# Small tiles, key sums and loads in a new order, and three of eight modulation rows on TensorE, in a hybrid pooling and DeltaNet block

**Profiler page.** The page is one execution under the profiler, slowest core; times in us unless marked ns, Lnnn a source line. Parts: engine busy times, 40 slices in busy tenths (PEclk is TensorE's granted clock), DMA queues, the critical chain, the costliest instruction groups (busy, mean ns, idle before and its releaser), DMA issues.

```text
span 647.1 us, 14960 instructions; the slowest of 8 cores (632.3 to 647.1 us)
## 1 busy us (share of the span) xinstructions
PE 540.3 (84%) x6055; PEld 419.4 (65%) x6055; DVE 386.1 (60%) x641; ACT 212.4 (33%) x304; POOL 238.1 (37%) x137
## 2 busy tenths in 40 slices
PE   0766887998999999498779989989878669999983
PEld 0344657887888788386548667676657237877772
DVE  0688737667755687576556537547424446975642
ACT  1533422232322123115140151141044016665750
POOL 7354243321223446158081070040006400736582
PEclk9999797796899899889997999999879788999998
DMA  8958323344434255813000000000245355599920
GB/s 237 332 167 235 94 66 110 118 131 130 133 129 128 100 198 192 237 31 104 4 4 3 4 4 4 4 2 5 76 188 196 138 218 202 204 351 329 370 105 32
DMA packets 18232, 85.98 MB, mean 133 GB/s; under 512 B 2100, under 2 KB 2804, under 8 KB 12916
## 3 DMA queue, kind: packets, MB, share of 16 engines
q1 hardware_dynamic: 17312, 83.70, 38.5%
q10 hardware_dynamic: 628, 1.25, 0.8%
q0 software_dynamic: 224, 0.08, 0.2%
HBM read 84.49 MB, written 0.52 MB: 131 GB/s over the span
## 4 chain that ended last, share of the span: by engine, by line
PE 55%; DVE 15%; issue 10%; ACT 7%; DMA 7%; POOL 4%; ACTq 0%; DVEq 0%; SPq 0%; POOLq 0%
PE ps L1531 15%; PE ps L1713 7%; PE ps L1668 7%; PE ps L1459 5%; PE ps L1875 4%; PE ps L1566 4%; DVE ps L1004 4%; DMA w_raw<-w_in 3%; DMA g_raw<-w_gu 2%; POOL d_lo L717 2%; PE ps L1574 2%; PE ps L1834 2%; PE ps L1895 2%; ACT Um L897 2%; PE ps L1674 2%
## 5 line engine op out<-in xcount | busy, mean ns | idle before, releaser
L636 POOL TENSOR_TENSOR w_lo<-w_raw,w_hi 128x1024 fp32r<-128x1024 f32 x26 | 66.5, 2559 | 124.1 <-ACT w_hi L768 123.9
L717 POOL TENSOR_TENSOR d_lo<-d_raw,d_hi 128x2048 fp32r<-128x2048 f32 x11 | 56.8, 5168 | 113.1 <-ACT d_hi L866 113.1
L1459 PE MATMUL ps<-ones,tri 128*128 128x512 bf16 x222 | 61.3, 398 | 15.8 <-ACT xsq L763 6.9
L768 ACT ACTIVATE w_hi<-w_raw 128x1024 fp32r<-128x1024 f32 x26 | 27.4, 1057 | 136.4 <-DMA w_raw<-w_in 136.4
L1409 DVE TENSOR_TENSOR g_lo<-g_raw,g_hi 128x2048 fp32r<-128x2048 f32 x20 | 57.6, 2906 | 19.3 <-ACT g_hi L861 19.3
L1531 PE MATMUL ps<-hn_hi,w_lo 128*128 128x512 f32 x160 | 55.0, 427 | 8.6 <-POOL w_lo L636 8.6
L1531 PE MATMUL ps<-hn_lo,w_hi 128*128 128x512 f32 x160 | 52.6, 412 | 0.0
L1531 PE MATMUL ps<-hn_hi,w_hi 128*128 128x512 f32 x160 | 51.5, 404 | 0.0
L1115 DVE SCALAR_TENSOR_TENSOR ada_acc<-ada_w,cols,ada_acc 128x1024 f32<-128x1024 f32 x28 | 45.0, 1607 | 8.4 <-DMA ada_w<-w_ada 5.9
L1049 DVE SCALAR_TENSOR_TENSOR acc<-ps,cols,acc 128x1023 f32<-128x1023 f32 (+2 forms) x36 | 46.1, 1281 | 4.1 <-DVE acc L1049 0.5
L885 ACT ACTIVATE Xq<-ps 128x192 f32<-128x192 f32 x40 | 13.2, 331 | 102.6 <-PE ps L1713 102.6
(11 more groups left out here) (255 smaller groups left out, 1169.7 us busy)
## 6 DMA issues: line engine op xcount, KB each, us to landing
g_raw<-w_gu SPq DMA_DIRECT2D x22, 1024.0 KB, 10.4
ada_w<-w_ada SPq DMA_DIRECT2D x32, 512.0 KB, 6.4
w_raw<-w_in SPq DMA_DIRECT2D x26, 512.0 KB, 4.7
d_raw<-w_down SPq DMA_DIRECT2D x11, 1024.0 KB, 7.3
ada_mw<-w_adam SPq DMA_DIRECT2D x8, 1024.0 KB, 11.4
hn_f<-x_t SPq DMA_DIRECT2D x8, 512.0 KB, 10.5
wo<-w_out SPq DMA_DIRECT2D x1, 4096.0 KB, 15.0
gate_m<-b_ada ACTq DMA_DIRECT2D x1, 512.0 KB, 5.5
```

The costliest lines, as they stand in the source:

```text
L636: g.tensor_tensor(w_lo[t % WS][:, :, :], w_raw[t % WS][:, :, :], w_hi[t % WS][:, :, :].bitcast(F32), ALU.subtract).then_inc(s_wlo, 1)
L717: g.tensor_tensor(d_lo[j % DS][:, :, :], d_raw[j % DS][:, :, :], d_hi[j % DS][:, :, :].bitcast(F32), ALU.subtract).then_inc(s_dlo, 1)
L768: a.activation(w_hi[t % WS][:, :, :], w_raw[t % WS][:, :, :], ACT.Copy).then_inc(s_whi, 1)
L1459: t_.matmul(ps[:, b, :], tri[:, :].bitcast(BF16)[:, 0:P], ones[:, :].bitcast(BF16).unsqueeze(1).to_broadcast([P, 2, 2 * P]), start=True, s ...
```

**Old kernel.**

| what | value |
|---|---|
| time, median of 3 (range) | 653.93 us (652.92 to 664.92) |
| profiled execution, its own time | 648.69 us |
| its span, slowest core (all cores) | 647.1 us (632.3 to 647.1) |
| busy: PE / PEld / DVE / ACT / POOL | 540.3 / 419.4 / 386.1 / 212.4 / 238.1 us |
| HBM traffic | 84.49 MB read, 131 GB/s over the span |

**Reference program.**

```python
mod = silu(c) @ w_ada + b_ada                        # c: (1, 1024), w_ada: (1024, 6144)
sh_m, sc_m, gt_m, sh_f, sc_f, gt_f = split(mod, 6)
hn = rms_norm(h, norm_mix_gain) * (1 + sc_m) + sh_m
u, qkv, z, b, a = split(hn @ w_in, splits)           # 256 | 3*768 | 768 | 6 | 6 columns
y_pool = pool_mixer(u, w_pool, pool_scale)
q, k, v = split(silu(causal_conv4(qkv)), 3)          # q and k then l2-normalised
y_gdn = chunk_gated_delta_rule(q, k, v, g(a), beta(b)) # then rms norm and silu(z) gate
h = h + gt_m * (concat(y_pool, y_gdn) @ w_out)
h = h + gt_f * (swiglu(modulate(rms_norm(h), sh_f, sc_f) @ w_gate_up) @ w_down)
return rms_norm(h, norm_final_gain)
```

**Patch.**

`mixer_rows` multiplies rows 5 to 7 of each modulation block on TensorE: the stationary operand `c_pad[:, r, :]` is 128 x 128, zero but for its first column, which holds c, so the product lands in PSUM row 0 with zeros below; VectorE adds its five rows on top. Of the blocks' PSUM, two banks take turns. The small items are spread anew: q1 moves behind kv 2, nothing stands behind kv 1, and z2 to z5 stand behind kv 11. `key_norms(n - 2)`, `gate_half` and `ffn_columns(0)` move into the middle of later kv items on TensorE, and `kk(0)` (first products of the delta rule), `ffn_columns(1)` and `decay_args(1)` move in front. SyncE issues the weight loads of the items up to the next kv item before the `ada` loads. ScalarE squares x before it takes the silu of c.

```diff
+MD = 5
-SMALL_AFTER = [[("q", 0), ("q", 1)], [("q", 2)], [("u", 0)], [("u", 1)], [("q", 3)], [("q", 4)],
-               [("q", 5)], [("z", 0)], [("z", 1)], [("z", 2)], [("z", 3)], [("z", 4), ("z", 5)]]
+SMALL_AFTER = [[("q", 0)], [], [("q", 1)], [("u", 0)], [("u", 1)], [("q", 2)], [("q", 3)], [("q", 4)],
+               [("q", 5)], [("z", 0)], [("z", 1)], [("z", 2), ("z", 3), ("z", 4), ("z", 5)]]
...
# SyncE
-            for n in range(1, NKV):
-                while t < NS and t <= AT[("kv", min(n + 1, NKV - 1))]:
+            for n in range(NKV):
+                done = AT[("kv", max(n + 1, 2))] if n + 1 < NKV else NS
+                while t < NS and t - WS < done:
                     w_load(t)
                     t += 1
-                for i in range(ADA_PIECES[n]):
+                while q < 4 * KT and q - AW < sum(ADA_PIECES[:n + 1]):
                     ada_load(q)
                     q += 1
-                    if i == 0 and t < NS and STREAM[t][0] != "kv" and n < NKV - 1:
-                        w_load(t)
-                        t += 1
...
# GpSimd
+            g.memset(c_pad[:, :, :], 0.0).then_inc(s_cpad, 1)
...
-            pool.wait_ge(s_proj, used(("kv", NKV - 1)))
+            pool.wait_ge(s_proj, NS - 2)
             decay_weights(0)
...
# ScalarE: the squares of x in front of the silu of c
+            for k in range(KT):
+                act.wait_ge(s_x[k], 16)
+                a.activation(xsq[k][:, :], hn_f[:, k, :], ACT.Square).then_inc(s_xsq, 1)
             act.wait_ge(s_cols, 1)
             a.activation(cols[:, CT_C:CT_C + KT], cols[:, CT_C:CT_C + KT], ACT.Silu)
...
# VectorE, mixer_block
+                dve.wait_ge(s_mpart, j + 1)
+                part = ps[:, 4 + j % 2, 0:MC]
+                for r in range(MD):
+                    dst = ada_macc[j % 2][:, :] if r == MD - 1 else part
+                    if r:
+                        dve.wait_ge(s_macc, MD * j + r)
+                    v.scalar_tensor_tensor(out=dst, in0=ada_mw[j % AM][:, r, :],
+                                           scalar=cols[:, CT_C + r:CT_C + r + 1], in1=part,
+                                           op0=ALU.mult, op1=ALU.add).then_inc(s_macc, 1)
...
             dve.wait_ge(s_cs, 1)
+            dve.wait_ge(s_cpad, 1)
+            v.tensor_copy(c_pad[:, :, 0:1],
+                          cols[:, CT_C + MD:CT_C + KT].unsqueeze(2)).then_inc(s_cpad, 1)
...
# VectorE, the loop over kv items: kv_conv(n) now stands before gate_half and ffn_columns
...
# TensorE
             def mixer_sums(j):
-                pe.wait_ge(s_macc, KT * (j + 1))
-                if j:
-                    pe.wait_ge(s_mod, j)
+                pe.wait_ge(s_macc, MD * (j + 1))
...
+            def mixer_rows(j):
+                pe.wait_ge(s_adam[j % AM], 16 * (j // AM + 1))
+                pe.wait_ge(s_cpad, 2)
+                if j >= 2:
+                    pe.wait_ge(s_mod, j - 1)
+                for r in range(MD, KT):
+                    last = t_.matmul(ps[:, 4 + j % 2, 0:MC], c_pad[:, r - MD, :],
+                                     ada_mw[j % AM][:, r, :], start=(r == MD), stop=(r == KT - 1))
+                last.then_inc(s_mpart, 1)
+
+            mixer_rows(0)
+            mixer_rows(1)
             mixer_sums(0)
             keep_clock(0, 10)
+            mixer_rows(2)
+            mixer_sums(1)
             pe.wait_ge(s_hhi, 1)
             keep_clock(1, 6)
             for k in range(KT):
-                if k + 1 < KT:
-                    mixer_sums(k + 1)
+                if k + 3 < KT:
+                    mixer_rows(k + 3)
+                if k + 2 < KT:
+                    mixer_sums(k + 2)
...
# TensorE, window_project
                 for k in range(KT):
+                    if n in (4, 7) and k in (1, 5):
+                        gate_half(2 * (n // 3 - 1) + k // 4)
+                    if n == 10 and k == 2:
+                        ffn_columns(0)
+                    if n <= HEADS + 1 and k == KT - 1:
+                        key_norms(n - 2)
...
# TensorE, the loop over kv items
-                if n in (3, 6):
-                    gate_half(2 * (n // 3 - 1))
-                if n == 9:
-                    ffn_columns(0)
-                if 1 <= n <= HEADS:
-                    key_norms(n - 1)
...
-                if n == NKV - 1:
-                    ffn_columns(1)
                 for item in SMALL_AFTER[n]:
                     small_project(item)
                     if item == SMALLS[-2]:
                         decay_args(0)
+                        ffn_columns(1)
+                        kk(0)
...
                 for cc in pair:
-                    kk(cc)
-                    if cc == 0:
+                    if cc == 1:
                         decay_args(1)
+                    if cc:
+                        kk(cc)
```

More of the change, by code:

```diff
@@ L210, in build_program @@
     bm1 = at("bm1", ACC0 + 2 * KB, [KT])
+    c_pad = at("c_pad", ACC0 + 3 * KB, [KT - MD, P])
     AW = 3
@@ L343, in build_program @@
         s_mcols = sem("mixer_columns_summed")
+        s_cpad = sem("c_columns_padded")
+        s_mpart = sem("mixer_rows_multiplied")
         s_mod = sem("mixer_columns_ready")
@@ L483, in ada_mixer_load @@
                 if j >= AM:
-                    sy.wait_ge(s_macc, KT * (j - AM + 1))
+                    sy.wait_ge(s_macc, MD * (j - AM + 1))
                 sy.dma_start(ada_mw[j % AM][:, :, :].rearrange("p r n -> p (r n)"),
@@ L512, in _ @@
             q, t = ADA_PIECES[0], WS
-            for n in range(1, NKV):
-                while t < NS and t <= AT[("kv", min(n + 1, NKV - 1))]:
+            for n in range(NKV):
+                done = AT[("kv", max(n + 1, 2))] if n + 1 < NKV else NS
+                while t < NS and t - WS < done:
                     w_load(t)
                     t += 1
-                for i in range(ADA_PIECES[n]):
+                while q < 4 * KT and q - AW < sum(ADA_PIECES[:n + 1]):
                     ada_load(q)
                     q += 1
-                    if i == 0 and t < NS and STREAM[t][0] != "kv" and n < NKV - 1:
-                        w_load(t)
-                        t += 1
-            for t in range(t, NS):
-                w_load(t)
             sy.wait_ge(s_rowp, 6)
@@ L760, in _ @@
                          ACT.Silu).then_inc(s_cs, 1)
-            for k in range(KT):
-                act.wait_ge(s_x[k], 16)
-                a.activation(xsq[k][:, :], hn_f[:, k, :], ACT.Square).then_inc(s_xsq, 1)
             def w_hi_copy(t):
@@ L779, in _ @@
                 if k == 5:
-                    act.wait_ge(s_macc, KT * 6)
+                    act.wait_ge(s_macc, MD * 6)
                     for m, row in ((2, gate_m), (5, gate_f)):
@@ L995, in mixer_block @@
                 dve.wait_ge(s_adam[j % AM], 16 * (j // AM + 1))
[L996 to L1007, removed]
+                dve.wait_ge(s_mpart, j + 1)
[7 more added lines that the diff above has]
+                                           op0=ALU.mult, op1=ALU.add).then_inc(s_macc, 1)
             def mixer_columns(j):
                 dve.wait_ge(s_mcols, j + 1)
-                v.tensor_scalar(gcol[:, j:j + 1], ps[:, 5, 0:1], bm1[:, j:j + 1],
+                v.tensor_scalar(gcol[:, j:j + 1], ps[:, 4 + j % 2, 0:1], bm1[:, j:j + 1],
                                 cols[:, CT_GAIN + j:CT_GAIN + j + 1], ALU.add, ALU.mult)
-                v.tensor_scalar(mcol[:, j:j + 1], ps[:, 5, 1:2], cols[:, CT_B + j:CT_B + j + 1],
+                v.tensor_scalar(mcol[:, j:j + 1], ps[:, 4 + j % 2, 1:2], cols[:, CT_B + j:CT_B + j + 1],
                                 None, ALU.add).then_inc(s_mod, 1)
@@ L1163, in _ @@
                                     ALU.add).then_inc(s_ssk, 1)
+                kv_conv(n)
                 if n in (3, 6):
@@ L1167, in _ @@
                     ffn_columns(0)
-                kv_conv(n)
                 for kind, i in SMALL_AFTER[n]:
@@ L1485, in mixer_sums @@
             def mixer_sums(j):
-                pe.wait_ge(s_macc, KT * (j + 1))
-                if j:
-                    pe.wait_ge(s_mod, j)
+                pe.wait_ge(s_macc, MD * (j + 1))
                 for n in range(2):
-                    last = t_.matmul(ps[:, 5, n:n + 1], ada_macc[j % 2][:, n * P:(n + 1) * P],
+                    last = t_.matmul(ps[:, 4 + j % 2, n:n + 1], ada_macc[j % 2][:, n * P:(n + 1) * P],
                                      ones[:, 0:1], start=True, stop=True)
                 last.then_inc(s_mcols, 1)
+            def mixer_rows(j):
[9 more added lines that the diff above has]
+            mixer_rows(1)
             mixer_sums(0)
             keep_clock(0, 10)
+            mixer_rows(2)
+            mixer_sums(1)
             pe.wait_ge(s_hhi, 1)
@@ L1524, in window_project @@
             def window_project(item, bank):
-                t = AT[item]
+                t, n = AT[item], item[1]
                 pe.wait_ge(s_wlo, t + 1)
                 for k in range(KT):
```

(20 more changed lines are left out.)

**Estimate beforehand.** VectorE was taken to bound 29 to 84 us, the limit then passing to TensorE, and TensorE 84 to 300 us. Gains of 3 + 8.6 + 3.9 + 4 + 2.7 = 22 us, less 2 for new waits, gave 634 us, between 621 and 647.

**Outcome.** Run time went down by 3.6%.

The changed kernel takes 629.8 us (median of 4) where the one before took 652.9 and 653.9 us: a ratio of 0.9636, interval 0.9608 to 0.9664. The ratio leaves out the slow executions: one of the changed kernel (649.0 us, with cores 6 and 7 at a granted clock of 0.89 and 0.88) and two of the kernel before (664.9 and 667.5 us). So between 17 and 24 us came off. The profiled execution took 629.4 us with a span of 626.7 us (core 2).

What follows compares the result with a forecast made beforehand.

Steps and rivals of the forecast that it cites:

- The limit of the modulation stage passes from VectorE to TensorE at little gain: Modulation stage, 29 to 84 us: TensorE becomes the limit at 5 to 6.3 us a block, counted as 3 us gained.
- A falling clock in the first stage: First stage: TensorE's granted clock falls, a block takes 8 us, stage ends 16 us later, kernel stays at about 649 us.
- Block 0 starts 4 us later: Start of the modulation stage: block 0 begins some 4 us later, since it now waits for TensorE.
- the squares start 1 to 2 us sooner: First stage: the squares of x start 1 to 2 us sooner.
- From 84 to 300 us TensorE's idle time lies on the path: From 84 to 300 us: TensorE is the limit, and what it idles lies on the path.
- the new queue order removes the 8.6 us wait for low weights: 84 to 300 us: a weight load queued behind ada loads causes the wait; new queue order removes it, 8.6 us.
- z2 and z3 behind the last kv item fill a wait of 2.7 us: Behind the last kv item: z2 and z3 fill the wait for its convolution, 2.7 us.
- The key sums cost a wait of 3.9 us: 84 to 300 us: the wait for squared keys goes, since the sums move to later items, 3.9 us.
- about 4 us of low clock in the b/a stage: The b/a stage, at a clock of 0.82, gets back an estimated 4 us as TensorE stays busy.
- the sum of 22 us: Whole kernel: 3 + 8.6 + 3.9 + 4 + 2.7 = 22 us gained, before 2 us off for new waits.

**Why the prediction was right in its total, and wrong in its parts.**

The gain has two main causes of about the same size. First, in the modulation stage a block takes 4.50 us instead of 5.98, since three of its eight rows moved from VectorE to TensorE, and the stage ends 10.8 us sooner (75.8 against 86.6 us). Put alone into the kernel before, with the squares of x ahead of the silu, this gave 640.3 us beside 650.5, a ratio of 0.9854, and the delta rule's chain opened 13.8 us earlier (282.8 against 296.6 us). Second, the new order of small items, key sums and loads keeps TensorE's clock up: from the end of the modulation stage to the opening of the delta rule the same matmuls keep TensorE busy for 187.1 us at a granted clock of 0.94, where they took 194.8 us at 0.89, while its waiting stays nearly the same (13.2 against 14.3 us). The new order alone gave 640.5 us, 0.9893 (interval 0.9803 to 0.9982), the delta rule opening 10.6 us earlier, with 183.4 us busy at 0.96 and 14.4 us idle. Predicted were 634 us within 621 to 647; 629.8 us came.

- *The limit of the modulation stage passes from VectorE to TensorE at little gain, 5 to 6.3 us a block, 3 us for the stage.* The limit passed as forecast, but the size was wrong: a block took 4.50 us, and seven steps of 1.48 us less make 10.4 of the 10.8 us. The three fp32 products of 256 columns took 1.29 us (estimated 1.3 to 2.6), the sums 0.34 (0.7), the key products 2.87 (2.99). The estimate started from the mean of 859 ns that a recorded pass of 512 columns had before. That mean misleads twice. Here are those eight passes, and then the 48 passes of the new rows (shortest, median and longest in ns):

```profile
L1594 PE MATMUL ps<-ada_acc,ones x8: 591/864/1160, 148.3 to 212.2; 128*128 128x512 f32 x8
L1498 PE MATMUL ps<-ada_mw,c_pad x48: 377/379/382, 29.9 to 61.8; 128*128 128x256 f32 x48
```

  Half of the eight passes ran at the lower clock, at some 1100 ns, and half at full clock, at some 600. And a pass's record runs on into the next pass: at full clock two of them start 0.43 us apart (0.94 us at a clock of 0.50), and the passes of 256 columns, recorded with 379 ns, follow each other in 0.215 us, six of them in 1.29 us. That this is the low end of the estimate is luck: it was reached with half the passes at twice their price.
- *A falling clock in the first stage is the strongest way to not faster.* It did not come. With the new first stage the clock of this stage is 0.96, with the old one 0.88. The terms given for this case (3 us of gain lost, the stage 16 us longer) add up to 653 us, and not to the 649 us stated.
- *Block 0 starts 4 us later, the squares start 1 to 2 us sooner.* Both were too small and cancel: VectorE stands 5.2 us waiting for TensorE's first rows, and the mean of the squares is ready 3.4 us sooner (25.9 against 29.3 us), as they no longer wait for the silu of c. Five rows instead of eight on VectorE make up for the rest. With the old first stage in the changed kernel the sums of block 0 start at 33.9 us, with the new one at 34.5 us.
- *From 84 to 300 us TensorE's idle time lies on the path, and the new queue order removes the 8.6 us wait for low weights.* This step failed. That wait went, others came, and the idle time of the stretch fell by about 1 us (14.3 to 13.2). With the old queue order put back the changed kernel took 631.8 us, and the delta rule opened at 276.1 us, no later than with the new one (275.3 and 277.7 in two traces). Weights still stand behind ada loads, whose pace VectorE sets.
- *z2 and z3 behind the last kv item fill a wait of 2.7 us.* Right in direction, for another reason, and too small. With both ahead of kv item 11 again the kernel took 635.0 us, and TensorE stood still for 12.9 us for z3's weights (3.6 us until the queue was free, 8.2 of load, 3.5 of split), a time in which the changed kernel works on item 11. The delta rule opened 5 to 7.5 us later. A good part of what goes there comes back as a tail: from item 11's end to the delta rule's second masked product 31.5 us instead of 17.7, of which 5.3 are the two items, at the lower clock.
- *The key sums cost a wait of 3.9 us, and about 4 us of low clock in the b/a stage.* Right in the clock, wrong in the wait. With the sums early again the kernel took 634.8 us against 630.8; TensorE was busy 4.9 us longer and idle 1.5 us less up to the delta rule, at a clock of 0.90 instead of 0.93. The stretch of low clock behind the b/a projection shrank from 17.0 to 10.3 us on the slowest cores, worth 3.4 us at half speed. What the prediction left out is the clock behind that stage: 1.00 instead of 0.85 for the first kv items, with 0.84 instead of 0.90 at their end. Why the clock stays up there with the new order is not shown beyond the part that the key sums have in it; the moves of `gate_half` and `ffn_columns` into the kv items, and of `kk(0)` and `decay_args(1)` forward, were never put back alone.

So the sum of 22 us, against 19 to 21 us at the opening of the delta rule, fitted by luck. The first stage was undersized by about 8 us (3 against 10.8). Behind it 15 us of waits were forecast and about 1 came, and 4 us of clock were forecast where 7 to 8 us of busy time went.

The Trainium skill (SBUF — State Buffer, SBUF: two separate sides) says that VectorE and GpSimd share a port pair which one instruction holds for its whole duration, VectorE's when it has two inputs in SBUF and GpSimd's reads SBUF, while the other is blocked. The trace agrees: an ada product (a modulation row times c, added up by VectorE) that finds GpSimd idle takes 1.28 us, and one that starts during a split of GpSimd 3.24 us, as two views of the changed kernel show (VectorE's instructions, then GpSimd's, 202 to 213 us):

```profile
203.58 7.95 DVE L1115 SCALAR_TENSOR_TENSOR ada_acc<-ada_w,cols,ada_acc 128x1024 f32<-128x1024 f32 x3
```

```profile
203.73 6.71 POOL L636 TENSOR_TENSOR w_lo<-w_raw,w_hi 128x1024 fp32r<-128x1024 f32 x2 [6.78 <-ACT w_hi L768]
```

Three ada products end after 7.95 us instead of an estimated 4.1 (three times 1.28 and the gaps between them), and the next weight load is issued behind the third, at 212.0 us. Over the kernel the ada products took 52.4 us instead of 46.8 (medians of the cores). With the old queue order put back they took 47.4 us, and the kernel was no faster (631.8 us): these collisions cost VectorE time, but no time of the kernel that the runs show.

**What to carry to other kernels.**

A stage that passes from one engine to another gains what the new limit leaves. On TensorE price that limit by the distance from one pass to the next at a known clock, and not by the mean of the recorded durations: here it was 0.43 us at full clock where the records had 0.86 us on average. Before a wait is booked as a gain, add up the idle time of the whole stretch: here the 8.6 us wait went and the sum fell by 1 us. Compare the busy time of the same work at its clock too: that is where the new order gained. Where short items stand between long ones and their weights come late, put a long item, its weights loaded already, in front of the short one: here that kept a stall of 12.9 us away. And measure each part of a change alone, at a mark inside the kernel: the total can fit while the terms are wrong.

**What the runs showed of the hardware.**

In seven of the nine traces one or two pairs of neighbouring cores (0 and 1, 2 and 3, 4 and 5, or 6 and 7) got a lower clock than the others from the delta rule on, and one of them set the time. The changed kernel with the old queue order, core 6 and core 0, same execution:

```profile
276.90:631.00 354.10, 312.03 (x4892) 237.19 (x4892) 186.55 (x369) 121.24 (x204) 111.06 (x52) 0.85 0.32 112
```

```profile
275.00:617.00 342.00, 293.95 (x4892) 220.81 (x4892) 192.24 (x369) 121.32 (x204) 113.25 (x52) 0.92 0.33 116
```

The same 4892 matmuls take 312 us of TensorE's time at 0.85 and 294 us at 0.92, and the stretch 12 us longer. In that execution, from 540 to 600 us, cores 2, 3, 6 and 7 had a clock of 0.81 and cores 0, 1, 4 and 5 one of 1.00, so two pairs on different dies were held back and two were not. In the profiled execution of the kernel before, all cores had 0.93 to 0.95 from the delta rule on; in the second trace of the changed kernel cores 2 and 3 had 0.87 and 0.88, the others 0.92 to 0.93. Such 12 us are half of the change's effect or more, so runs of this kernel are better compared at a mark ahead of it.
